# Issuing the value-cache page loads from SyncE in place of GpSimd, in a hybrid decoder step

**Trace summary.** The page is one execution under the profiler, slowest core; times in us unless marked ns, Lnnn a source line. Parts: engine busy times, 40 slices in busy tenths (PEclk is TensorE's granted clock), DMA queues, the critical chain, the costliest instruction groups (busy, mean ns, idle before and its releaser), DMA issues.

```text
span 2073.2 us, 35669 instructions
## 1 busy us (share of the span) xinstructions
PE 1849.7 (89%) x14217; PEld 1690.5 (82%) x14217; DVE 1061.7 (51%) x1400; ACT 540.6 (26%) x822; POOL 439.4 (21%) x519
## 2 busy tenths in 40 slices
PE   5775788588777799999999999969999999999998
PEld 4674565465555489999999999969999999999997
DVE  2589999989894435332333332384323353323321
ACT  4231232221312033221222232312313332212221
POOL 1221221232333002420241100022304223202300
PEclk8897898788888789999999999989999999999999
DMA  6238776799996612322332322201222323222321
GB/s 202 84 94 266 249 255 204 245 317 341 346 328 204 239 62 86 98 92 92 90 94 93 104 62 81 79 17 62 92 92 82 102 82 102 92 92 83 101 92 62
DMA packets 201918, 288.04 MB, mean 139 GB/s; under 512 B 12993, under 2 KB 149778, under 8 KB 201506
## 3 DMA queue, kind: packets, MB, share of 16 engines
q1 hardware_dynamic: 178442, 214.83, 32.3%
q0 software_dynamic: 21136, 68.64, 9.8%
q10 hardware_dynamic: 2208, 2.75, 0.4%
HBM read 274.96 MB, written 11.21 MB: 138 GB/s over the span
## 4 chain that ended last, share of the span: by engine, by line
PE 71%; DVE 13%; issue 7%; DMA 5%; ACT 2%; POOLq 1%; POOL 1%; SPq 0%; ACTq 0%; DVEq 0%
PE ps L1604 17%; PE ps L1606 17%; PE ps L1605 17%; PE ps L1425 4%; PE ps L1427 4%; PE ps L1426 4%; DMA vbuf<-in_cache_v 3%; DVE kbuf L1109 2%; DVE Sc L1112 2%; PE ps L1460 2%; POOLq L498 1%; PE ps L1671 1%; PE ps L1485 1%; PE ps L1493 1%; PE ps L1393 1%
## 5 line engine op out<-in xcount | busy, mean ns | idle before, releaser
L488 DVE TENSOR_TENSOR w_lo<-raw,w_hi 128x1024 fp32r<-128x1024 f32 x238 | 328.1, 1387 | 485.0 <-ACT w_hi L481 483.6
L1604 PE MATMUL ps<-xg_hi,w_hi 128*128 128x260 f32 x1408 | 399.2, 284 | 0.5 <-DVE sTs L1380 0.5
L1606 PE MATMUL ps<-xg_hi,w_lo 128*128 128x260 f32 x1408 | 398.9, 283 | 0.0
L1605 PE MATMUL ps<-xg_lo,w_hi 128*128 128x260 f32 x1408 | 397.7, 282 | 0.0
L1425 PE MATMUL ps<-w_hi,xg_hi 128*128 128x256 f32 (+1 forms) x1200 | 363.6, 303 | 26.8 <-ACT dvn L780 7.1
L481 ACT ACTIVATE w_hi<-raw 128x1024 fp32r<-128x1024 f32 x248 | 258.6, 1052 | 458.6 <-PE ps L1606 401.3
L1426 PE MATMUL ps<-w_lo,xg_hi 128*128 128x256 f32 (+1 forms) x1200 | 354.8, 296 | 0.0
L1427 PE MATMUL ps<-w_hi,xg_lo 128*128 128x256 f32 (+1 forms) x1200 | 353.7, 295 | 0.0
L1604 PE MATMUL ps<-h_hi,w_hi 128*128 128x260 f32 x1024 | 289.3, 282 | 0.0
L1606 PE MATMUL ps<-h_hi,w_lo 128*128 128x260 f32 x1024 | 289.1, 282 | 0.0
L1605 PE MATMUL ps<-h_lo,w_hi 128*128 128x260 f32 x1024 | 289.1, 282 | 0.0
(11 more groups left out here) (267 smaller groups left out, 2527.9 us busy)
## 6 DMA issues: line engine op xcount, KB each, us to landing
kbuf<-in_cache_k SPq DMA_DIRECT2D x256, 256.0 KB, 4.4
vbuf<-in_cache_v POOLq DMA_DIRECT2D x256, 256.0 KB, 4.6
raw<-in_w_ffn_up SPq DMA_DIRECT2D x64, 512.0 KB, 3.8
raw<-in_w_ffn_down SPq DMA_DIRECT2D x64, 512.0 KB, 3.5
raw<-in_w_in_odd SPq DMA_DIRECT2D x48, 512.0 KB, 3.8
raw<-in_w_in_even SPq DMA_DIRECT2D x36, 512.0 KB, 5.5
raw<-in_w_out_odd SPq DMA_DIRECT2D x24, 512.0 KB, 3.6
raw<-in_w_out_even SPq DMA_DIRECT2D x12, 512.0 KB, 3.6
```

The lines of the kernel that those rows point to most:

```text
L488: dve.tensor_tensor(w_lo[:, c.slot], raw[:, c.slot % 2], w_hi[:, c.slot].bitcast(F32), ALU.subtract).then_inc(lo_made, 1)
L1604: pe.matmul(out, wh, xh, start=kk == 0, stop=False, skip_group_check=True)
L1605: pe.matmul(out, wh, xl, start=False, stop=False, skip_group_check=True)
L1606: mm_ = pe.matmul(out, wl, xh, start=False, stop=kk == KC * groups - 1, skip_group_check=True)
```

**Timings so far.**

| what | value |
|---|---|
| median of 3 runs | 2074.88 us (2073.11 to 2076.83) |
| the profiled execution | 2074.88 us, span 2073.2 us |
| busy PE / DVE / ACT / POOL | 1849.7 / 1061.7 / 540.6 / 439.4 us |
| mean granted TensorE clock | 0.935 |
| pages of keys and of values | 256 and 256, 256 KB each |
| median issue to landing, key / value page | 4.4 / 4.6 us |

**Computes.**

```python
def even_mixer(h, pos, s0, k_past, v_past, w_in, w_out, ...):
    proj = h @ w_in                                   # retention q, k, v, gate; diff q, k, v
    ro, s_fin = retention(rq, rk, rv, s0)
    ro = head_group_norm(ro) * silu(rg)
    k_all = concatenate([k_past, dk], axis=1)
    v_all = concatenate([v_past, dv], axis=1)
    do = diff_attn(dq, k_all, v_all, pos, k_pos, lam) # (softmax(q1 k1) - lam softmax(q2 k2)) v
    do = rms_norm(do, sub_g) * (1.0 - lam_init)
    return concatenate([ro, do], axis=-1) @ w_out, s_fin, dk, dv

k_past = cache_k[e][page_table].reshape(Bs, past, H_DIFF, 2 * DH_DIFF)   # 8 x 32 pages of 128 x 512
v_past = cache_v[e][page_table].reshape(Bs, past, H_DIFF, DV_DIFF)       # 8 x 32 pages of 128 x 512
```

**Patch.** The four page loads of every value group are issued by SyncE: the first group before x is saved (its buffer lies outside xT), the second after it, and each later one in the plan's step V, behind the step's key pages. GpSimd keeps the w_lo of the first macro steps and the maxima, and no longer waits for the page table or for x_saved. Buffers and waits for a free buffer are the same.

```diff
@@ SyncE
             sp.wait_ge(pt_loaded, 16)
             for k in range(LOW_KEYS):
                 keys_in(k)
+            for n in range(LOW_QUADS):
+                values_in(sp, n)
             sp.wait_ge(xg_lo_made, KD)
             sp.wait_ge(x_saved, 16)
             for k in range(LOW_KEYS, K_SLOTS):
                 keys_in(k)
+            for n in range(LOW_QUADS, Q_SLOTS):
+                values_in(sp, n)
             for m in range(N_IN + 1):
                 for t in range(NT + 1):
                     if m < N_IN and t == 3:
@@ SyncE, steps of the plan
                         if step[0] == "K" and step[1] > 0:
                             keys_in(step[1] - 1 + K_SLOTS)
+                        if step[0] == "V" and step[1] > 0:
+                            values_in(sp, step[1] - 1 + Q_SLOTS)
                 if m < N_IN:
                     in_chunk(2 * m + AHEAD + 3)
@@ GpSimd
             pool.wait_ge(xg_lo_made, KD)
             pool.wait_ge(lo_made, AHEAD)
-            pool.wait_ge(pt_loaded, 16)
-            pool.wait_ge(x_saved, 16)
-            for n in range(Q_SLOTS):
-                values_in(pool, n)
             for m in range(N_IN + 1):
                 for t in range(NT + 1):
                     if m < LO_SWITCH and t == 1:
@@ GpSimd, steps of the plan
                             pool.partition_all_reduce(mxa, mx8, P, bass.bass_isa.ReduceOp.max).then_inc(all_max, 1)
-                        elif kind == "V" and i > 0:
-                            values_in(pool, i - 1 + Q_SLOTS)
```

**Effect.** The kernel now needs 0.73% more time.

The changed kernel takes 2092.73 us (median of 11 runs, 2079.18 to 2101.96), the kernel before 2076.24 us in its 11 runs. The ratio is 1.0073 with a 95% interval of 1.0051 to 1.0094: slower by about 16 us.

What follows compares the result with a forecast made beforehand. VectorE was taken to set the pace from 188 to 640 us, with PE only following and a PE gap in the prologue. 5 us off the prologue and about 2 off the stream: 2074.9 - 7 = 2068 us, range 2042 to 2106.

Steps and rivals of the forecast that it cites:

- The prologue: Before the first value step: GpSimd, without value pages, makes w_lo before PE wants it; about 5 us off.
- The block behind GpSimd's maximum: Stream: value pages no longer queue behind GpSimd's 124.3 us wait for VectorE's row maximum; about 2 us left over after added waits.
- SyncE's load: 340 to 650 us: 166 more value pages make 138 us, fit into 180 of waiting; slack about 42 us, issue speed doesn't bind.
- The strongest rival: Stream: SyncE's in-order waits couple, PE falls behind VectorE, 12 macro steps at 3 us each, 2106 us; slower had chance 0.40.

**Why the prediction was wrong.**

The forecast was 2068 us, slightly faster; the kernel became slower by 16 us, 2092.73 against 2076.24 us. The main cause is that SyncE's order and its issue time of 0.81 us a page put the value pages out late, in the stream and at its end. The value pages follow two key pages that wait for VectorE's score of earlier keys; in one tile of the trace the last of the four left 4.5 us after that score and landed 4.4 us later, while PE waited. With values issued ahead of keys, and one value group ahead of the retention states, the same pages on the same engine and queue took 2072.8 us, 20 us less than the changed kernel. The whole loss behind the prologue is 26 us, as the kernel with only its first eight value pages moved took 2066.8 us. How these 20 us divide between the order and the issue time can't be said, as each counts only with the other.

**The prologue: right in kind, too small.** The prediction took 5 us off, because GpSimd no longer issues eight value pages ahead of a part of the weights (w_lo) that PE needs. PE's gap between 50 and 60 us vanished (10.00 us busy in place of 5.36), and the first value step came 7.3 us earlier. With only the first eight pages moved to SyncE the kernel took 2066.8 us against 2076.9, so this part is worth about 10 us by the medians and 7 by the spans (2066.4 and 2073.2). The term was read from PE's idle time in one stretch; PE's granted clock there also rose from 0.90 to 1.00 (2.4 GHz throughout), which that reading left out. Whether that makes the difference was not shown.

**The block behind GpSimd's maximum: it went, and no gain from it shows.** The prediction counted on freeing the value pages that stood behind GpSimd's wait for VectorE's row maximum. PE's longest wait for values fell from 17.5 to 6.8 us, but its waits in all rose from 65.6 to 98.4 us. But with only the first eight pages moved, and that block left in place (waits up to 21.6 us), the kernel was the fastest of all that were run, 2066.8 us. The block was not removed by itself, so that its own worth stays open.

**SyncE's load: the arithmetic held, the conclusion failed.** The prediction took 0.83 us a page, found that the value pages fit into SyncE's waiting time, and foretold about 42 us of slack from 340 to 650 us. Measured were 0.82 us an issue and 47.5 us of waiting, with 305 pages and 15 weight chunks issued there in place of the 316 and 17 that it counted. It then held that what fits does not bind, that the added waits would cost about what the freed block gives, and that the stream would be 2 us shorter. That is the step that failed: the stream became 17.3 us longer. Waiting time of SyncE is not slack when it lies in a loop: VectorE's score releases SyncE, SyncE issues one page after another with the value pages last, the pages release PE, and PE's results release VectorE. The prediction held that VectorE sets the pace and PE only follows it; but VectorE was busy 95% and 87% of the two halves of the stream before, and 91% and 85% after, so the lateness reached it too. The runs separate wait and issue time. Copying all of SyncE's waits onto value loads that stayed with GpSimd cost 2 to 3 us (2079.5 against 2076.9). Copying a stand-in for the issue time of the two key pages too, with the queues still apart, gave 2095.2 against 2075.7. A stand-in somewhat heavier, 7.8 us a tile in place of 6.2, gave 2115.8. And with both reorderings SyncE waited no more than in the changed kernel (98.0 against 105.0 us from 181 to 665 us), with 20 of the 26 us gone.

**The strongest rival was on the right side with the wrong mechanism.** It put the loss on SyncE's in-order waits, 3 us in each of 12 macro steps, at 2106 us. The waits alone are 2 to 3 us; the rest needs the issues that stand ahead of the value pages.

**The tail was missed.** The prediction had no term for the eight retention-state loads, which SyncE issues in 9.3 us ahead of a value group that PE needs; it put this end of the stream at nothing. The stage from the first state load to the last state update grew from 41.7 to 48.0 us; with that group moved ahead of the states it was 40.2 us, and the kernel took 2087.0 in place of 2092.7 us. That is again order together with issue time.

**The shared hardware queue is not the main cause.** Value pages landed sooner after their issue, in 3.7 us at the median against 4.9 us, and the DMA share stayed at 0.91 in the second half of the stream. A loss of this size appears without the shared queue, when GpSimd is given the waits and a stand-in for the issues (2095.2 us), and goes to within 6 us with it, when SyncE's order is changed (2072.8 against 2066.8 us). Whether the queue has a part in those 6 us stays open. Reading the page numbers ahead of the wait gave 2086.2 us, but its interval overlaps that of the changed kernel, so that the part of the table reads in the issue time is open as well.

The Trainium skill, page "DMA: Bandwidth & Descriptors", section "Issuing engines are not separate DMA queues", says that DMAs started on different engines run on the same DMA engines, and that issuing on several engines saves only the sequencer's time, "which is usually small relative to the DMA itself". The first half agrees with these traces: the DMA share of the two halves of the stream was 0.74 and 0.91 with two issuing engines and 0.73 and 0.91 with one. The second half does not hold for this kernel: a page takes 0.81 us of sequencer time and lands in 3.7 us, and eight such issues a tile, in the order that the change gave them, cost more than the prologue gained.

**What to carry to other kernels.**

When loads of two streams are put on one engine, it is not enough that their issue time fits into that engine's idle time. Count, for the load that its consumer waits for, what is issued between the event that releases the engine and that load, and try the order in which the load with the fewest buffers goes first. Here value groups with two buffers stood behind keys with four; with the values first, and nothing else changed, the kernel took 2081.1 in place of 2092.7 us. Look also for a long burst of issues, since what stands behind it can be late by as much: here one value group stood behind 9.3 us of state loads. And don't take the consumer's summed waits for the loss: with only the waits copied PE waited 90.8 us for values and with the changed kernel 98.4, but the one cost 2 to 3 us and the other 26 behind the prologue.

**What the runs showed of the hardware.**

One page load with its number from a table in SBUF took SyncE 0.81 us in the changed kernel: 0.27 us for the table read, 0.33 us for the DMA instruction, the rest register steps and gaps between them. On GpSimd the same took 0.90 us in the kernel before, with 0.54 us for the DMA instruction. The Trainium skill, page "DMA: Bandwidth & Descriptors", section "Latency and other measured facts", states a floor of about 600 ns for such a read (`tensor_load`); the trace of the kernel before has medians of 268 ns on SyncE and 287 ns on GpSimd, and the measurement decides.

The issue of a 512 KB state load slows when many follow each other: in the changed kernel the first four took SyncE 0.50 to 0.51 us each and the last four 1.33 to 2.13 us, 9.3 us in all. The weight chunk of the same size just ahead of them took 0.39 us. What holds the later ones up was not looked into.

The changed kernel scatters more than the one before, 22.8 us between its lowest and highest run against 7.6 us. With both reorderings the scatter is 10.8 us. The longer runs show the lower mean granted clock (2079.18 us at 0.936, 2101.96 us at 0.929); which of the two brings the other was not looked into.
